# First token tile summed on TensorE, tail reordered, spare weight buffers kept for block 20

### What does this kernel compute?

```python
h = h + mixer(rmsnorm(h))
m = rmsnorm(h)
# top 4 of 32 experts for each row; softmax over their logits gives the gate
for each row t, expert e in top4(t):
    u = m[t] @ w_up[e] + b_up[e]                  # 1024 -> 2048, gate and linear part interleaved
    glu, lin = min(u[0::2], 7), clip(u[1::2], -7, 7)
    y[t] += gate[t, e] * ((glu * sigmoid(1.702 * glu) * (lin + 1)) @ w_down[e] + b_down[e])
h = h + y
h = h + sigmoid(rmsnorm(h, g_ple) @ w_ple_gate) * (p @ w_ple)
out = rmsnorm(h, g_final)
```

### What was edited?

The spare buffers take the first three chunks of block 20 in place of block 1, so SyncE's and TensorE's loops are cut in two there, and the load of the first gate chunk moves from behind block 2 to behind block 21. For the first tile TensorE adds the four planes in PSUM, through matmuls with the identity, and VectorE's additions of that tile go. In the tail ScalarE's and VectorE's copies of the second-last block's rows come before the rounding and splitting of gate chunks 2 and 3, and chunk 4's come later still. The two gain vectors are read as 128 rows in place of one row that is broadcast, and waits on `y_add` are renumbered.

```diff
+STASH = 20
             for l in range(3):
-                sp.dma_start(ahead[l][:], w_up[1, l]).then_inc(ahead_in, 16)
+                sp.dma_start(ahead[l][:], w_up[STASH, l]).then_inc(ahead_in, 16)
...
-                    if not first and isinstance(i, int) and i == 2 and l < 3:
+                    if not first and isinstance(i, int) and i == STASH and l < 3:
                         continue
...
-                        src = w_up[2, l] if l < 3 else w_up[1, l]
+                        src = w_up[1, l]
...
             body(2, False)
-            sp.dma_start(gate_r[0][:], A["w_ple_chunks"][1]).then_inc(ple_in, 16)
...
-            with sp.Fori(PEEL, end) as i:
+            with sp.Fori(PEEL, STASH) as i:
+                body(i, False)
+            body(STASH, False)
+            body(STASH + 1, False)
+            sp.dma_start(gate_r[0][:], A["w_ple_chunks"][1]).then_inc(ple_in, 16)
+            with sp.Fori(STASH + 2, end) as i:
                 body(i, False)
...
-            sp.wait_ge(y_add, 4)
+            sp.wait_ge(bd_mm, 1)
             tile_rows(2)
...
# ScalarE
             silu(nb - 1, TB + 12 * nb - 8)
-            round_ple(2)
-            round_ple(3)
             act.wait_ge(scattered, 16 * nb - 32)
             y_copy(nb - 2, TB + 12 * nb - 4)
...
-            round_ple(4)
+            round_ple(2)
+            round_ple(3)
             act.wait_ge(tiles_done, TB + 12 * nb)
...
             nc.scalar.activation(yh[0:CAP, 3 * LB:], yn[0:CAP], ACT.Copy).then_inc(yh_done, 1)
+            round_ple(4)
# VectorE
             turn_act(acT2, nb - 1)
-            split_ple(2)
             dve.wait_ge(scattered, 16 * nb - 32)
             side_rows(nb - 2, TB + 12 * nb - 4)
+            split_ple(2)
             split_ple(3)
-            split_ple(4)
...
-            add_rows(0)
             dve.wait_ge(tiles_done, TB + 12 * nb)
...
             h_rows(0)
             n_low(0)
+            split_ple(4)
             add_rows(1)
# TensorE
-            with pe.Fori(PEEL, end) as i:
+            with pe.Fori(PEEL, STASH) as i:
                 body(i, False)
+            body(STASH, False)
+            with pe.Fori(STASH + 1, end) as i:
+                body(i, False, True)
...
                         ins = mmul(ps[:, 2 * BIAS_SLOT[t] + n, :], Sel[0:CAP, P * t:P * t + P], y[0:CAP, 512 * n:512 * n + 512],
-                                   start=False, stop=(y is yl))
-                    if t == 0 and n == 0:
-                        ins.then_inc(bd_half, 1)
+                                   start=False, stop=(y is yl and t > 0))
+                    if t == 0:
+                        for k in range(TOPK):
+                            if k % 2 == 0:
+                                pe.wait_ge(y_in if k else x_in[0], 16 if k else 48)
+                            ins = mmul(ps[:, 2 * BIAS_SLOT[0] + n, :], ident[:], yk[0][:, k, 512 * n:512 * n + 512],
+                                       start=False, stop=(k == TOPK - 1))
+                        if n == 0:
+                            ins.then_inc(bd_half, 1)
```

More of the change, by code:

```diff
@@ L623, in _ @@
                 sp.dma_start(bd3[NEXP * g:NEXP * g + NEXP].bitcast(F32), bs_dram[:, g % 2, 2 * FF:]).then_inc(bd_in, 16)
-            sp.dma_start(gple[:], A["g_ple"].broadcast_to([P, D])).then_inc(gf_in, 16)
+            sp.dma_start(gple[:], A["g_ple_rows"]).then_inc(gf_in, 16)
             for l in range(DNC):
@@ L647, in _ @@
             sp.wait_ge(gsum_done, 1)
-            sp.dma_start(gfin[:], g_final.broadcast_to([P, D])).then_inc(gf4_in, 16)
-            sp.wait_ge(y_add, 4)
+            sp.dma_start(gfin[:], A["g_final_rows"]).then_inc(gf4_in, 16)
+            sp.wait_ge(bd_mm, 1)
             tile_rows(2)
@@ L654, in _ @@
                 sp.dma_start(gfi4[TS * j:TS * j + TS], g_final[:, cols].broadcast_to([TS, QD])).then_inc(gf4_in, 16)
-            sp.wait_ge(y_add, 6)
+            sp.wait_ge(y_add, 2)
             tile_rows(3)
@@ L1717, in add_rows @@
                 y = yk[i % 2] if i < NT - 1 else yk4
[L1718 to L1724, removed]
+                for k in range(0, TOPK, 2):
+                    dve.wait_ge(pair_sum, 2 * (i - 1) + k // 2 + 1)
                     if k:
@@ L1749, in h_rows @@
                 w = WF[i]
-                dve.wait_ge(y_add, 2 * i + 4)
+                if i:
+                    dve.wait_ge(y_add, 2 * i)
+                else:
+                    dve.wait_ge(x_in[0], 48)
                 if i == 0:
@@ L2312, in _, with body @@
             slot_rows(range(NT))
-            def body(i, first):
+            def body(i, first, late=False):
+                stash = isinstance(i, int) and i == STASH
                 for l in range(UPC):
-                    if not first:
-                        pe.wait_ge(landed[l], 16 * (used[l] - lead[l]) + 16 * i + 16)
-                    elif l < 3:
+                    if stash and l < 3:
                         pe.wait_ge(ahead_in, 48)
                     else:
-                        pe.wait_ge(landed[l], 16 * used[l] + 32)
+                        pe.wait_ge(landed[l], 16 * (used[l] - (lead[l] if late else 0)) + 16 * i + 16)
                     if l == 0:
@@ L2325, in body @@
                         pe.wait_ge(xh_done, i + 1)
-                    up_chunk(l, xT1 if first else xT, ahead[l] if first and l < 3 else raw[l])
+                    up_chunk(l, xT1 if first else xT, ahead[l] if stash and l < 3 else raw[l])
                 pe.wait_ge(ah_done, i)
@@ L2492 @@
         a["w_down"][0].reshape(NEXP, DNC, 2, P, D).transpose(0, 1, 3, 2, 4).reshape(NEXP, DNC, P, CH))
+    arrays["g_ple_rows"] = np.ascontiguousarray(np.tile(a["g_ple"].reshape(1, D), (P, 1)))
+    arrays["g_final_rows"] = np.ascontiguousarray(np.tile(a["g_final"].reshape(1, D), (P, 1)))
     arrays["g_mix_rows"] = np.ascontiguousarray(np.tile(a["g_mix"], (P, 1)))
```

### What does the profiler show before the change?

How to read it: one execution, slowest core, us unless ns; L and a number is a source line. 1 busy time by engine, 2 the same in 40 slices (tenths; PEclk the granted TensorE clock), 3 DMA queues, 4 the chain that set the end, 5 groups by cost and what they waited for, 6 DMA issues and landing times.

```text
span 1555.0 us, 38382 instructions
## 1 busy us (share of the span) xinstructions
PE 1498.0 (96%) x16304; PEld 853.0 (55%) x16304; DVE 730.9 (47%) x1619; ACT 242.8 (16%) x443; POOL 104.0 (7%) x136
## 2 busy tenths in 40 slices
PE   8999999999999999999999999999999999999397
PEld 8999999998443334433344334433344333343196
DVE  5357333344445335453354434453344543455474
ACT  5433322232100000000000000000000000001244
POOL 1000000000000000100000000000000000000140
PEclk9999999999999999999999999999999999999699
DMA  7411922353989999999999999999999999999551
GB/s 253 161 55 55 312 83 82 139 196 123 378 330 400 407 409 409 410 396 408 408 410 405 399 406 409 408 391 403 402 403 403 394 401 403 404 401 365 204 183 45
DMA packets 83467, 491.93 MB, mean 316 GB/s; under 512 B 13950, under 2 KB 19174, under 8 KB 30052
## 3 DMA queue, kind: packets, MB, share of 16 engines
q1 hardware_dynamic: 76260, 473.51, 77.7%
q0 software_dynamic: 7056, 17.56, 3.3%
q10 hardware_dynamic: 96, 0.07, 0.0%
HBM read 478.45 MB, written 29.79 MB: 327 GB/s over the span
## 4 chain that ended last, share of the span: by engine, by line
PE 73%; DMA 12%; SPq 5%; DVE 5%; ACT 2%; issue 2%; POOL 0%; POOLq 0%; DVEq 0%; ACTq 0%
PE ps L2257 34%; PE ps L2267 17%; PE ps L1908 9%; DMA raw<-w_up 8%; PE ps L2098 3%; SPq L609 3%; DMA raw<-w_ple_chunks 2%; PE ps L1848 2%; PE ps L1849 2%; PE ps L1850 2%; PE ps L2254 1%; SPq L597 1%; DVE hq L1727 1%; PE ps L1972 1%; ACT S L831 1%
## 5 line engine op out<-in xcount | busy, mean ns | idle before, releaser
L2257 PE MATMUL ps<-raw,xT 128*32 128x512 f32 x6072 | 663.9, 594 | 6.3 <-DMA raw<-w_up 6.3
L2257 PEld LDWEIGHTS ps<-raw,xT 128*32 128x32 f32 x6072 | 191.7, 110 | 461.5 <-issue 417.4
L2267 PE MATMUL ps<-raw,acT 128*32 128x256 f32 x6144 | 338.0, 379 | 2.9 <-DMA raw<-w_down_rows 2.9
L2267 PEld LDWEIGHTS ps<-raw,acT 128*32 128x32 f32 x6144 | 199.7, 110 | 148.5 <-issue 18.6
L1621 DVE TENSOR_SCALAR gl<-ps 128x256 f32<-128x256 f32 x96 | 34.8, 418 | 456.3 <-ACT gl L1004 456.3
L1654 DVE STREAM_TRANSPOSE acT<-arow 32x192 f32<-32x192 f32 x512 | 189.1, 369 | 7.4
L1645 DVE STREAM_TRANSPOSE xT<-xg 32x256 f32<-32x256 f32 x372 | 161.7, 435 | 15.3 <-DMA xg<-m_rows,ius 9.7
L1004 ACT ACTIVATE gl<-ps 128x256 f32<-128x256 f32 x96 | 29.9, 385 | 668.9 <-PE ps L2257 668.9
L1908 PE MATMUL ps<-aTh,wh 128*128 128x272 f32 x512 | 107.3, 291 | 1.5 <-DVE qTl L1312 1.0
L1908 PE MATMUL ps<-aTh,wl 128*128 128x272 f32 x512 | 106.0, 288 | 0.0
L1908 PE MATMUL ps<-aTl,wh 128*128 128x272 f32 x512 | 105.6, 288 | 0.0
(11 more groups left out here) (385 smaller groups left out, 1306.5 us busy)
## 6 DMA issues: line engine op xcount, KB each, us to landing
raw<-w_up SPq DMA_DIRECT2D x253, 1024.0 KB
raw<-w_down_rows SPq DMA_DIRECT2D x128, 1024.0 KB
raw<-w_mix SPq DMA_DIRECT2D x25, 1024.0 KB
y_rows<-c_zero SPq DMA_DIRECT2D x4, 2176.0 KB, 21.4
yk<-y_rows SPq DMA_DIRECT2D x8, 1024.0 KB, 8.3
raw<-w_ple_chunks SPq DMA_DIRECT2D x4, 1024.0 KB, 7.8
ahead<-w_up SPq DMA_DIRECT2D x3, 1024.0 KB, 15.5
xin<-x_prompt SPq DMA_DIRECT2D x4, 512.0 KB, 6.7
```

The costliest lines, as they stand in the source:

```text
L2257: ins = mmul(ps[32 * j:32 * j + 32, b, :], xT[:, k, 32 * g:32 * g + 32], w[:, 512 * q:512 * q + 512], start=False, stop=(k == UPC - 1))
L2267: ins = mmul(ps[32 * j:32 * j + 32, bank + b, 0:LB], a, raw[slot][:, D * (k % 2) + LB * q:D * (k % 2) + LB * q + LB], start=(k == 0), stop ...
```

### How fast was the old version?

| what | value |
|---|---|
| time, median of 3 | 1551.65 us (1550.14 to 1553.39) |
| the profiled execution | 1556.83 us, span 1555.0 us |
| TensorE busy | 1498.0 us, 96% of the span |
| VectorE, ScalarE busy | 730.9 us, 242.8 us |
| chain of waits, share of the span | TensorE 73%, DMA 12%, SyncE's queue 5%, VectorE 5% |
| one block undisturbed (chain, from 1075.42 to 1107.41) | 31.99 us |
| TensorE waiting for weights in the blocks (waits, 1050 to 1430) | 4.8 us in 16 waits |
| ScalarE's first gate rounding that waited for its transfer (timeline) | begins at 1448.82 us |

### What happened to the run time?

Faster: a run takes 0.9% less time than it did.

The kernel takes 1537.47 us after the change (median of four runs, 1536.18 to 1539.55), where it took 1551.62 us (1550.14 to 1553.39). The ratio is 0.991, with a 95% interval of 0.9892 to 0.9927: 14.2 us faster, 11 to 17 by the interval.

A forecast was written before the change was run, and what follows sets the result against it. It took TensorE, then from about 1107 us the weight transfers, to bound the expert blocks, and waits behind gate roundings and VectorE's additions the tail. Savings of 5.5 + 9 + 2 = 16.5 us gave 1535 us, range 1528 to 1544.

The forecast's parts named there:

- The first step: Expert blocks: spare buffers kept for block 20 fill about 5.7 us of early DMA idling; transfers end about 5.5 us earlier.
- The second step: Tail: ScalarE's copy of the second-last block's down products goes ahead of two gate roundings, saving 8 to 10 of 16 us.
- The third term: Tail: TensorE adds four planes per half in place of VectorE's 8.4 us; about 4 us saved, 2 taken back.
- The step that failed: Identity matmuls in the tail: 0.44 us each, 0.88 at clock 0.50, so 3.5 us a half, 7 in all.
- The slower case: Identity matmuls take twice the estimate and TensorE waits from block 10 to 20, ending near 1556 us; slower given 0.03.

### Why was the prediction right, and which terms were mis-sized?

The main cause of the outcome is the order of the tail. With ScalarE's and VectorE's old order put back into the changed kernel it took 1547.63 us in place of 1537.47, so 10.2 of the 14.2 us hang on it. Added up in another order, the parts give 1551.73 us before, 1546.46 with the spare buffers alone, 1538.26 with the tail's order and the gain vectors as well (these three on one chip), and 1537.47 with the identity matmuls as well: 5.3, 8.2 and 0.8 us, where the prediction had 5.5, 9 and 2. It forecast 1535 us, within 1528 to 1544.

The first step was that the weight transfers idle early, for about 5.7 us from 420 to 450 us, and run late after 1107 us, and that other use of the spare buffers fills the gap. It held. The DMA share there is 1.01 in the traces with the new use, and 0.81 to 0.86 in those with the old. From block 22 to block 31 then pass 292.6 us in place of 295.9. TensorE itself also waited ahead of the gap, with the old use 1.0 to 2.1 us for one weight load near 413 us, with the new at most 0.4; how much of the gain goes through that wait was not separated. The buffers gain 5.3 us alone and 5.6 us when taken away from the changed kernel. Keeping the buffers for block 5 took 1536.27 us, no slower than for block 20. So the gain is the filled gap, wherever the three chunks are used, and not a stock for the late blocks. The transfers pace TensorE at the end, where its chain of waits runs through their loads, so bytes moved early shift the end of the last chunk.

The second step was that ScalarE's copy of the second-last block's rows need not wait behind the rounding of two gate chunks, and that 8 to 10 us of its 16 would show. It held with the 8.2 to 10.2 us above; that size was taken and not worked out from rows, so its closeness is partly luck. The trace shows where the rest went. Counted from TensorE's transposes of the routing weights, right behind that block's down product, the copy starts 16.2 us sooner than with the old order, the reading back of the planes 15.4 us sooner, and VectorE's first use of the first tile's sum 10.5 us sooner. Reading back takes longer beside the gate chunks: with VectorE's additions the wait from asking to the first planes was 5.96 us before and 11.63 us in the new order; the scatter took 4.7 us and then 7.5. The Trainium skill, "DMA: Bandwidth & Descriptors", section "Queues, rings and completion order", states that each DMA engine takes the work of a ring in order and goes round between the rings of several queues packet by packet; by that rule, SyncE's reading back stands behind its own gate chunks, and GpSimd's scatter shares the engines with them. The two longer times agree with it; no run here took the chunks away.

Putting the copy first in the kernel before, and nothing else, gave 6.5 us by its ratio. The rest of the order's worth, 1.7 to 3.7 us, probably comes from the fourth chunk's rounding and split, which the full change takes out of the way of the last block's rows: in the trace with only the copy first, VectorE began its additions as this split of 2.29 us ended. No run moved that chunk alone.

The third term, 2 us net for the identity matmuls, was mis-sized: 0.8 us were measured, and the runs of the two kernels overlap, so even its sign is not shown. The step that failed is the price of a matmul with the identity. The prediction took 110 ns for each of four column groups, 0.44 us at full clock and 0.88 at the clock of 0.50, 7 us in all. But that was the time of a record, and a plain fp32 matmul shows as two: 16 records stand for the 8 identity matmuls. A matmul took 0.86 us at full clock and 1.7 at the granted clock of 0.50, so the price was too low by a factor of two. Nor do the 4 us that it counted as saved follow from its figures: 8.4 us on VectorE less 3.5 for the first half are 4.9, and less 7 for both are 1.4. The halves took 5.64 and 3.60 us, 9.2 in all, and not 14, because the clock rose from 0.50 to full in the course of the first half. The first half's sum still starts 2.5 us sooner than with VectorE's additions, since VectorE's last copies no longer stand behind these. TensorE does the second half after the first, and that sum starts 32.3 us after the routing transposes with either way of adding. The gate product then starts only 1.0 us sooner, and the buffer for the third tile's planes is free 4.6 us later.

The slower case that the prediction named was that the identity matmuls cost twice as much and that TensorE starves for weights from block 10 to block 20. The doubled price came true, but no run shows the matmuls to cost time on the whole: 1537.47 us with them, 1538.26 without. The starving did not come: TensorE waited for no weights between 720 and 1050 us. The time from a weight load's issue to its landing grew from 12 us at block 3 to 26 us by 970 us, below the 29.5 us at which TensorE waits in the late blocks.

### What carries over to other kernels?

An engine that works in order should do first what a long chain hangs on, and then what waits for a transfer; look for a copy whose input is long ready, behind an instruction that a DMA released. Where transfers pace the end, look for idle time of the DMA queues hundreds of us earlier: here some 5 us of it were worth about their length, whether the bytes were for block 5 or for block 20. Adding on TensorE paid little here, as the halves ran one behind the other, most of the first at half clock, and held the source buffer longer.

### What did the runs show of the hardware?

GpSimd's copy of 128 indices, ahead of the scatter of the second-last block's rows, took 0.18 us in every kernel with ScalarE's copy first, and 2.14 us in those with the old order, where VectorE's split of a gate chunk ran beside it. That is 2 us on the path that the order also saved; its cause was not tested on its own.

A plain fp32 matmul of 512 columns through the full array took 0.86 us, in two records that follow each other by 0.43, at a granted clock of 1.00, the higher level of 2.4 GHz. A reduced fp32 one (the selection matmuls of the second tile) followed the one ahead by 0.23 us in the same stretch, so plain fp32 costs 3.7 of those. The Trainium skill, "FP8 and Floating Point Precision", section "TensorE Precision Notes", counts four passes through the array for true fp32; the trace agrees, with 0.86 us against an estimate by that page of 0.92, four times 0.23. Count the matmuls in the code, and not the records.
